# Attention's weighing with V as the stationary operand

### What does this kernel compute?

```python
def forgetting_attention(h, w_in, b_f, w_out):
    proj = h @ w_in
    q, k, v, f_logit = jnp.split(proj, [D_MODEL, 2 * D_MODEL, 3 * D_MODEL], axis=-1)
    ...
        s = jnp.einsum('bhqd,bhkd->bhqk', qb, k, preferred_element_type=jnp.float32) * scale
        s = s + cb[..., :, None] - c[:, :, None, :]
        ...
        p = jax.nn.softmax(s, axis=-1).astype(v.dtype)
        return jnp.einsum('bhqk,bhkd->bhqd', p, v)
    ...
    return o @ w_out

def reference(...):
    for i in range(DEPTH):
        h = rms_norm(x, mixer_norm_w[i])
        if i % N_MIXERS == 0:
            x = x + forgetting_attention(...)
        else:
            x = x + spatial_gating_mixer(...)
        x = x + swiglu_ffn(rms_norm(x, ffn_norm_w[i]), ffn_w_in[i], ffn_w_out[i])
    return rms_norm(x, final_norm_w)
```

### What was edited?

The weighing goes by pairs of heads: V's 64 columns of a head are the stationary operand in one half of the array's columns, ET moves with 128 columns, and the output comes as features by tokens, so the transposes of the output are gone. The inverse sums, one for each token and head, are spread over the features by products with the identity (`spread_inverse`), copied by ScalarE, and multiplied in by VectorE. The last `ao` item is split instead of plain, the high slots are laid out anew, and the order around the last heads changes.

```diff
--- before.py
+++ after.py
@@ -72,7 +72,7 @@
 PIECED = [0, 1, N_ITEMS - 2, N_ITEMS - 1]
 
 WHOLE = FIRST["su"]
-PLAIN = [FIRST["ao"] + 2, FIRST["ao"] + 3, *range(WHOLE, N_ITEMS)]
+PLAIN = [FIRST["ao"] + 2, *range(WHOLE, N_ITEMS)]
 SPLIT_AT = []
 _split = 0
 for _n in range(N_ITEMS):
@@ -111,11 +111,18 @@
     return sum(1 for m in range(n + 1) if m not in PIECED and m not in PLAIN) + len(before)
 
 
-HI_SLOT, HI_AFTER = {}, {}
-for _n in range(WHOLE):
-    HI_SLOT[_n] = _n % 2 if FIRST["k"] <= _n < FIRST["ao"] else _n % HI_SLOTS
-    HI_AFTER[_n] = max([m for m in HI_SLOT if m < _n and m not in PLAIN and HI_SLOT[m] == HI_SLOT[_n]], default=-1)
-HI_AFTER[FIRST["ao"] + 6] = HI_AFTER[FIRST["ao"] + 7] = FIRST["ao"] - 1
+def high_slot(n):
+
+    if n < FIRST["k"]:
+        return n % HI_SLOTS
+    if n < FIRST["ao"] + 2:
+        return n % 2
+    return 2 if n < FIRST["in0"] else (0, 1, 3, 2)[n % HI_SLOTS]
+
+
+HI_SLOT = {n: high_slot(n) for n in range(WHOLE) if n not in PLAIN}
+HI_AFTER = {n: max([m for m in HI_SLOT if m < n and HI_SLOT[m] == HI_SLOT[n]], default=-1) for n in HI_SLOT}
+HI_AFTER[FIRST["ao"] + 3] = HI_AFTER[FIRST["in0"] + 2] = FIRST["ao"] - 1
 
 
 
@@ -200,7 +207,7 @@
         room_at["own"] = top[0] - 8 * KD * P
         wt = place("wt", [P, KD, P])
         q_tok = at("q_tok", [P, D], F32, top[0] - 4 * D)
-        o_tok = at("o_tok", [P, D], F32, top[0] - 4 * D)
+        oN = at("oN", [P, PAIRS, P], F32, top[0] - 4 * D)
         ident = place("ident", [P, P])
         ones = place("ones", [P, P])
         fold = place("fold", [P, OWN])
@@ -222,8 +229,7 @@
         xl = place("xl", [P, KD, T], F32R)
         values_at = top[0]
         V = place("V", [P, 2, TT, BLK])
-        oT = at("oT", [P, KD // 2, 2, P], F32R, values_at)
-        o_plain = at("o_plain", [P, KD // 2, P], F32, values_at + 4 * KD * P)
+        oT = at("oT", [P, PAIRS, 2, P], F32R, values_at)
         x_in = at("x_in", [P, KD, T], F32, top[0] - 4 * TT * D)
 
         qz = place("qz", [P, PAIRS, 2, 2, P], F32R)
@@ -334,7 +340,8 @@
         k_done, k_scaled, kh_done, kl_done = sem("k_done"), sem("k_scaled"), sem("kh_done"), sem("kl_done")
         s_done, s_shifted, e_done = sem("s_done"), sem("s_shifted"), sem("e_done")
         e_turned, et_ready, pv_done = sem("e_turned"), sem("et_ready"), sem("pv_done")
-        o_ready, o_turned, oh_done, ol_done = sem("o_ready"), sem("o_turned"), sem("oh_done"), sem("ol_done")
+        sums_inverted, inverse_spread, inverse_copied = sem("sums_inverted"), sem("inverse_spread"), sem("inverse_copied")
+        o_ready, oh_done, ol_done = sem("o_ready"), sem("oh_done"), sem("ol_done")
 
         half_out = sem("half_out")
         x1_done, x1_sq, x1_turned = sem("x1_done"), sem("x1_sq"), sem("x1_turned")
@@ -391,8 +398,8 @@
         block = ctx.enter_context(nc.Block())
 
 
-        HI_AT = {1: 10, 5: 11, 9: 12, 13: 13}
-        LO_AT = {2: 10, 6: 11, 10: 12, 14: 13}
+        HI_AT = {1: 10, 5: 11, 9: 12, 14: 13}
+        LO_AT = {2: 10, 6: 11, 10: 12, 15: 13}
 
         def loads_before(n):
 
@@ -637,13 +644,17 @@
             def turned_copy(h):
                 act.wait_ge(e_turned, h + 1)
 
-                ge(act, pv_done, h - 1)
+                ge(act, pv_done, h // 2)
                 nc.scalar.activation(ET[:, h % 2, :], bank[4 + h % 2][:, :], ACT.Copy).then_inc(et_ready, 1)
 
+            def inverse_copy(b):
+                act.wait_ge(inverse_spread, b + 1)
+                nc.scalar.activation(oN[:, 4 * b:4 * b + 4, :], quad(bank[2 * b]), ACT.Copy).then_inc(inverse_copied, 1)
+
             def out_high(b):
-                act.wait_ge(o_turned, b + 1)
-                out_ = o_plain[:, :, :] if b else oT[:, :, 0, :]
-                nc.scalar.activation(out_, quad(bank[2 * b]), ACT.Copy).then_inc(oh_done, 1)
+                act.wait_ge(o_ready, b + 1)
+                r = slice(0, 4) if b == 0 else slice(6, 8)
+                nc.scalar.activation(oT[:, r, 0, :], oN[:, r, :], ACT.Copy).then_inc(oh_done, 1)
 
             keys_high(0, (0, 1))
             for h in range(H):
@@ -665,11 +676,14 @@
                 if h in HI_AT:
                     hi(HI_AT[h])
                 if h == H - 4:
+                    inverse_copy(0)
+                if h == H - 3:
                     out_high(0)
             turned_copy(H - 1)
-            hi(16)
+            inverse_copy(1)
+            hi(15)
             out_high(1)
-            for n in (17, 18):
+            for n in (16, 17, 18):
                 hi(n)
 
             def features_high(n, norm):
@@ -962,18 +976,24 @@
             keys_low(0)
             queries_low(1)
 
+            def inverted(b):
+
+                r = slice(8 * b, 8 * b + 8)
+                dve.wait_ge(e_done, 8 * b + 8)
+                nc.vector.reciprocal(rinv[:, r], rsum[:, r]).then_inc(sums_inverted, 1)
+
             def normalised(b):
 
-                r = slice(8 * b, 8 * b + 8)
-                dve.wait_ge(pv_done, 8 * b + 8)
-                chained(nc.vector.reciprocal(rinv[:, r], rsum[:, r]))
-                nc.vector.tensor_tensor(o_tok[:, b * BLK:(b + 1) * BLK].rearrange("p (h d) -> p h d", d=HD),
-                                        bank[6 + b].rearrange("p (h d) -> p h d", d=HD),
-                                        rinv[:, r].unsqueeze(2).broadcast_to([P, 8, HD]), ALU.mult).then_inc(o_ready, 1)
-
-            def out_low():
-                dve.wait_ge(oh_done, 1)
-                nc.vector.tensor_tensor(oT[:, :, 1, :], quad(bank[0]), oT[:, :, 0, :].bitcast(F32), ALU.subtract)\
+                dve.wait_ge(pv_done, 4 * b + 4)
+                dve.wait_ge(inverse_copied, b + 1)
+                r = slice(4 * b, 4 * b + 4)
+                nc.vector.tensor_tensor(oN[:, r, :], quad(bank[6 + b]), oN[:, r, :], ALU.mult)\
+                    .then_inc(o_ready, 1)
+
+            def out_low(b):
+                dve.wait_ge(oh_done, b + 1)
+                r = slice(0, 4) if b == 0 else slice(6, 8)
+                nc.vector.tensor_tensor(oT[:, r, 1, :], oN[:, r, :], oT[:, r, 0, :].bitcast(F32), ALU.subtract)\
                     .then_inc(ol_done, 1)
 
             dve.wait_ge(mask_loaded, 16)
@@ -981,7 +1001,7 @@
                 if h % 2 == 1 and h < H - 1:
                     keys_scaled((h + 1) // 2)
                 if h == 10:
-                    normalised(0)
+                    inverted(0)
                 dve.wait_ge(s_done, h + 1)
 
                 ge(dve, e_done, h - 1)
@@ -992,8 +1012,13 @@
                 if h in LO_AT:
                     lo(LO_AT[h])
                 if h == H - 4:
-                    out_low()
+                    normalised(0)
+                if h == H - 3:
+                    out_low(0)
+            inverted(1)
             normalised(1)
+            lo(15)
+            out_low(1)
             lo(16)
             lo(17)
 
@@ -1303,21 +1328,25 @@
                     ins = nc.tensor.transpose(quad(bank[4 + h % 2])[:, j, :], E[:, h % 2, j * P:(j + 1) * P], ident[:, :])
                 ins.then_inc(e_turned, 1)
 
-            def weigh(h):
-
-                pe.wait_ge(et_ready, h + 1)
+            def weigh(p):
+
+                pe.wait_ge(et_ready, 2 * p + 2)
                 for j in range(TT):
-                    ins = nc.tensor.matmul(bank[6 + h // 8][:, h % 8 * HD:(h % 8 + 1) * HD],
-                                           ET[:, h % 2, j * P:(j + 1) * P], V[:, h // 8, j, h % 8 * HD:(h % 8 + 1) * HD],
-                                           start=j == 0, stop=j == TT - 1)
+                    for a in range(2):
+                        h = 2 * p + a
+                        ins = nc.tensor.matmul(quad(bank[6 + p // 4])[MINE[a], p % 4, :],
+                                               V[:, h // 8, j, h % 8 * HD:(h % 8 + 1) * HD],
+                                               ET[:, a, j * P:(j + 1) * P], start=j == 0, stop=j == TT - 1)
                 ins.then_inc(pv_done, 1)
 
-            def turn_out(b):
-                pe.wait_ge(o_ready, b + 1)
+            def spread_inverse(b):
+                pe.wait_ge(sums_inverted, b + 1)
                 for i in range(4):
-                    ins = nc.tensor.transpose(quad(bank[2 * b])[:, i, :], o_tok[:, (4 * b + i) * P:(4 * b + i + 1) * P],
-                                              ident[:, :])
-                ins.then_inc(o_turned, 1)
+                    for a in range(2):
+                        h = 8 * b + 2 * i + a
+                        ins = nc.tensor.matmul(quad(bank[2 * b])[MINE[a], i, :], rinv[:, h:h + 1].broadcast_to([P, HD]),
+                                               ident[:, :], start=True, stop=True)
+                ins.then_inc(inverse_spread, 1)
 
             def deep_part(n, b0, lhs, k0, first, last, k, b):
 
@@ -1363,15 +1392,14 @@
                 if k == 1:
                     used(ins)
 
-            def attention_out_plain(i):
-                n = FIRST["ao"] + i
+            def attention_out_plain():
```

(38 more changed lines are left out.)

### Where does the old version spend its time?

The page is one execution under the profiler, slowest core; times in us unless marked ns, Lnnn a source line. Parts: engine busy times, 40 slices in busy tenths (PEclk is TensorE's granted clock), DMA queues, the critical chain, the costliest instruction groups (busy, mean ns, idle before and its releaser), DMA issues.

```text
span 418.9 us, 4868 instructions; the slowest of 8 cores (413.9 to 418.9 us)
## 1 busy us (share of the span) xinstructions
PE 397.5 (95%) x1894; PEld 276.4 (66%) x1894; DVE 223.9 (53%) x268; ACT 214.9 (51%) x276; POOL 43.6 (10%) x42
## 2 busy tenths in 40 slices
PE   8999999999999899999999999989999899997674
PEld 8878878788888776788888887764543444442222
DVE  2896568763564537899888888794100300000004
ACT  5846257676554746987787777843120412112002
POOL 2431000321111100000000000155050000000000
PEclk9999999999999969999999999999999999999997
DMA  7999999952220959999899999999999999999960
GB/s 194 329 324 331 329 311 321 335 171 102 100 102 0 300 165 289 273 327 314 275 300 334 338 334 332 335 310 347 333 338 334 341 336 325 342 325 334 341 216 25
DMA packets 19801, 116.31 MB, mean 278 GB/s; under 512 B 2610, under 2 KB 3011, under 8 KB 6724
## 3 DMA queue, kind: packets, MB, share of 16 engines
q1 hardware_dynamic: 19040, 114.89, 83.7%
q10 hardware_dynamic: 740, 1.12, 1.0%
HBM read 115.75 MB, written 0.26 MB: 277 GB/s over the span
## 4 chain that ended last, share of the span: by engine, by line
PE 75%; DMA 10%; DVE 8%; ACT 4%; issue 2%; SPq 1%; ACTq 0%; DVEq 0%
PE bank L1171 15%; PE bank L1173 14%; PE bank L1172 14%; PE bank L1478 11%; DMA raw<-w_out 8%; PE bank L1489 5%; PE bank L1499 3%; PE bank L1310 3%; DMA x_in<-x_all 2%; PE bank L1371 2%; DVE wl L819 1%; ACT wh L556 1%; PE bank L1303 1%; DVE wl L831 1%; DVE wl_queries L831 1%
## 5 line engine op out<-in xcount | busy, mean ns | idle before, releaser
L831 DVE TENSOR_TENSOR wl<-raw,wh 128x2048 fp32r<-128x2048 f32 x24 | 54.7, 2287 | 7.6 <-ACT wh L556 7.3
L556 ACT ACTIVATE wh<-raw 128x2048 fp32r<-128x2048 f32 x24 | 45.8, 1915 | 8.1 <-PE bank L1173 5.5
L1478 PE MATMUL bank<-raw,h_own 128*64 128x512 f32 x192 | 45.1, 601 | 1.2 <-DVE h_own L857 1.2
L831 DVE TENSOR_TENSOR wl<-raw,high 128x2048 fp32r<-128x2048 f32 x15 | 34.2, 2287 | 3.9 <-ACT high L556 3.9
L1110 DVE TENSOR_TENSOR xT<-xT,bank 128x256 f32<-128x256 f32 x4 | 1.7, 420 | 56.5 <-PE bank L1555 56.5
L556 ACT ACTIVATE high<-raw 128x2048 fp32r<-128x2048 f32 x15 | 28.7, 1918 | 4.4 <-PE bank L1173 4.4
L1171 PE MATMUL bank<-wl,hT 128*128 128x512 f32 x68 | 27.7, 407 | 0.6 <-DVE wl L831 0.5
L1124 DVE TENSOR_TENSOR aT<-bank,sg 128x128 f32<-128x128 f32 x11 | 3.2, 291 | 46.8 <-ACT sg L793 46.8
L1478 PEld LDWEIGHTS bank<-raw,h_own 128*64 128x64 f32 x192 | 12.4, 136 | 21.7 <-issue 19.5
L1171 PE MATMUL bank<-xl,wh 128*128 128x512 f32 x64 | 26.4, 412 | 0.0
L1173 PE MATMUL bank<-wh,hT 128*128 128x512 f32 x64 | 25.3, 396 | 0.0
(11 more groups left out here) (256 smaller groups left out, 851.1 us busy)
## 6 DMA issues: line engine op xcount, KB each, us to landing
raw<-w_in SPq DMA_DIRECT2D x30, 1024.0 KB, 20.2
raw<-w_out SPq DMA_DIRECT2D x15, 1024.0 KB, 9.4
raw<-w_su SPq DMA_DIRECT2D x7, 1024.0 KB, 13.9
raw_high<-w_in SPq DMA_DIRECT2D x6, 1024.0 KB, 11.1
raw<-w_q SPq DMA_DIRECT2D x4, 1024.0 KB, 24.0
raw<-w_k SPq DMA_DIRECT2D x4, 1024.0 KB, 27.3
raw<-w_ao SPq DMA_DIRECT2D x4, 1024.0 KB, 15.7
raw<-w_sv SPq DMA_DIRECT2D x4, 1024.0 KB, 11.6
```

Of the source, the lines that this page charges most:

```text
L556: nc.scalar.activation(hi_of(n), raw_of(n), ACT.Copy).then_inc(w_hi, 1)
L831: nc.vector.tensor_tensor(lo_of(n), raw_of(n), hi_of(n).bitcast(F32), ALU.subtract).then_inc(w_lo, 1)
L1478: ins = nc.tensor.matmul(bank[b][side(kk % 2), :], h_own[:, kk, :], piece(raw_of(n), k), start=kk < 2, stop=kk >= KD - 2)
```

### How fast was the old version?

| | before |
|---|---|
| time, median of 3 runs | 419.82 us (418.23 to 437.79) |
| the profiled execution | 421.17 us, span of its slowest core 418.9 us |
| TensorE busy | 397.5 us (95%) |
| VectorE, ScalarE, GpSimd busy | 223.9, 214.9, 43.6 us |
| DMA, mean | 278 GB/s, 116.31 MB |

### Did it help?

Run time went down by 1.0%.

The change makes the kernel a little faster: 416.57 us against 420.11 us, medians of six runs each. The ratio is 0.9895, with a 95% interval of 0.986 to 0.9931. By the ratio that is 4.4 us (2.9 to 5.9), by the medians 3.5, and the slowest cores of the two profiles are 4.4 us apart. Forecast were 4.8 us; the make-up came out otherwise. One of the six runs of before and two of after took 432 to 438 us (in those of after two cores had a mean granted clock of 0.92 to 0.93), and the ratio leaves these out.

A forecast was written before the change was run, and what follows sets the result against it. TensorE was taken to set the time in the head loop, with VectorE and ScalarE about half free and DMA mostly idle. Gains of 3.2 + 0.5 + 1.5 - 0.5 = 4.7 us gave 415 us, range 410.5 to 419.5.

The forecast's parts named there:

- The halves of the array overlap: Weighing in the head loop: 128-column records in alternating halves take 65 ns each, 1.04 us a pair instead of 1.68.
- 3.2 us net before the keys end: Head loop: six pairs weighed before the keys end save 3.8 us, the spread of the inverses costs 0.6 more.
- 1.5 us net from the tail: Behind the last turn: 11.0 us of work at full clock against 15.2 before, most of the 3.4 clock loss recurring.
- Most of the clock's loss again, as TensorE would wait longer for the last exponentials: Behind the last heads: most of about 3.4 us lost to the lower granted clock was expected to recur.
- 0.5 us given back by the extra split of the last item: Residual behind the attention: an extra split on VectorE may hold it up by 0.5 us.
- 0.5 us from moving a split past head 13: Behind the keys: last exponentials hang on ScalarE and VectorE; moving one split past head 13 gives perhaps 0.5 us.
- The stream of weights moves with TensorE: After the attention: later buffers are freed by TensorE's progress, so the weight stream moves with it; no separate size given.
- the sum of 4.7 us: Whole kernel: the forecast gain, 3.2 + 0.5 + 1.5 - 0.5 us.

### Why was the prediction right on the time and wrong on its make-up?

The main cause of the measured difference is twofold. First, in the attention, from the first head's scores to the first transpose of the attention's result, TensorE has 3.1 us less to do: busy 75.3 us instead of 78.4 on core 0. New waits take 1.6 us of that, so an ordinary core is 1.5 us faster (78.3 us instead of 79.8). The faster weighing brings this: with a pair's records ordered head by head the kernel took as long as before (ratio 1.0002). Second, in the kernel before the granted clock of single cores falls from 1.00 to 0.50 behind the last heads and costs up to 3.2 us in the profile; no core of the changed kernel fell. The time is that of the slowest of eight, so it counts: core 7 of before took 83.0 us for the attention, against 78.2 after. That the 3.5 to 4.4 us between the timed runs are these two is read from one profile of each kernel. On a later chip the cores at full clock were 3.1 us apart, again more than 1.5.

In what follows the loop goes from the first head's scores to the last head's, and the tail from there to the first transpose of the result.

- **The halves of the array overlap: right.** The forecast was 65 ns a record and 1.04 us a pair instead of 1.68; the trace has 1.02 us, 64 ns a record. That the alternation does it was shown by ordering the records head by head: at a clock of 0.81 a pair then takes 1.79 us instead of 1.22. The Trainium skill, "TensorE: Matmul & The Clock Gate", Part 3, says that products with few output columns run concurrently in different column groups of the array. The trace agrees, with 76 ns a record alternating against 112 ns head by head.
- **3.2 us net before the keys end: right in size, not in all its terms.** From the first scores to the last key product, core 7 takes 54.2 us instead of 57.3, 3.1 less. The sum had six pairs in place of twelve heads there; by the code it is five pairs in place of eleven, so one head's weighing of 0.84 us only moved behind the keys. The spread of the inverses cost 1.02 us against 0.44 for the transposes, as forecast. The whole loop is 3.4 us shorter, 59.5 us instead of 62.9. Behind the keys, half an output item of 1.5 us moved out of it, and a wait of 1.2 us for the low part of the last keys came in, which the sum had at nothing.
- **1.5 us net from the tail: this step failed.** The forecast set 11.0 us of work behind the last transposes of exponentials against 15.2 us on core 7, of which it put down 3.4 to the low clock, and expected most of these 3.4 again. Up to the first transpose of the result it took 13.3 us on cores 0, 3 and 7; in the kernel before it was 15.2 on core 7, but 12.0 on cores 0 and 3, whose clock had not fallen. So on an ordinary core this stretch grew, and its whole tail went from 16.9 to 18.8 us. 1.1 to 1.2 us of that is a new wait: the last inverse sums must now be ready before the spread, and VectorE has a split of 2.29 us ahead of them. With that split cut to 32 of its 2048 columns the tail was 17.6 or 17.7 us. Most of the other 0.7 us is that the last transposes begin 5.0 to 5.1 us after the last scores instead of 4.5, as TensorE now has two half items to compute there instead of one.
- **Most of the clock's loss again, as TensorE would wait longer for the last exponentials: wrong.** That wait, 1.4 us in the kernel before, is gone. No full-clock core of the changed kernel or of its variants fell in the tail, 0 of 20. What brings the fall about in the kernel before was shown in part: with five more products in place of the 1.4 us wait for the last exponentials, 0 of 8 cores fell instead of 5 of 12, and these eight are one execution. The wait alone is not enough, since seven of those twelve had it and kept the clock, and the changed kernel waits 1.2 and 1.1 us in the same stretch. What tells the cases apart stays open.
- **0.5 us given back by the extra split of the last item: about right.** Made plain again, the item costs TensorE eight records of 0.43 us, 3.44 us, instead of twelve of 0.233, 2.8, yet the tail stays at 18.7 to 18.8 us at full clock. Split, the first transpose of the residual waits 0.5 us for VectorE; plain, it does not. At 0.81 plain is 1.0 us longer.
- **0.5 us from moving a split past head 13: not borne out.** The 1.4 us wait for the last exponentials is gone, but the last transposes begin later all the same, and the moved split on VectorE now stands ahead of the last reciprocal, which makes the 1.1 us wait. No run puts the split alone back, so what the move is worth stays open.
- **The stream of weights moves with TensorE: right.** Between the attention and the own-token stage both kernels take 123.1 to 123.7 us, so what the attention saves is kept.

That the sum of 4.7 us came so close is in part luck. On core 7 the loop fell by 3.5 us and the tail by 1.3, near the 3.2 and 1.5, but in the tail two errors of the forecast met: some 2.7 us of clock loss that did not come again, and 13.3 us where it had 11.0. On the six ordinary cores the tail was forecast 3.4 us too short, and the whole gain is 1.5 us.

### What carries over to other kernels?

Before a stage's time is read as its cost, look at that stage on all cores: the slowest core's profile may hold a fall of the clock that its neighbours lack, and the end is the slowest of eight. Products with 64 output columns should alternate between the halves of the array, record by record; when all of one half came first, a pair's weighing kept only 0.17 of its 0.74 us (at a clock of 0.81), and the kernel's gain was gone. When a transpose of a result is replaced by a product of its scales, the scales come onto TensorE's path earlier, so their short instruction (here a reciprocal of 0.20 us) belongs ahead of long work in its engine's queue (here a split of 2.29 us). A stage that is cut at one instruction should be checked for work that moved across the cut: here 1.5 us of products did, and loop and tail are only comparable as a sum.

### What was not expected of the hardware?

- Cores of one run differ in their granted clock: in the profile of the changed kernel on another chip cores 0, 1, 4 and 5 had 1.00 in the whole attention and cores 2, 3, 6 and 7 had 0.81, with loops of 59.5 and 67.2 us for the same instructions. On another chip all eight had 0.81.
- At 0.81 the change is worth more on each core, 3.2 us (90.3 to 87.1) instead of 1.5. From the first to the last head's scores it is 5.0 us less instead of 3.4, and behind them 1.8 more, much as at full clock. TensorE's busy time falls by 4.5 us instead of 3.1 (core 2 of either kernel), and its idle time grows by 1.2 instead of 1.6. A pair's weighing saves 0.74 us instead of 0.66, eight times, which is 0.6 of the 1.4 us more.
- Five more products of 0.23 us in the wait for the last exponentials took no time in the kernel before: all eight cores kept 1.00, and their attention took 79.8 us, as on the cores that kept the clock without them. That execution took 415.59 us. It can't be set beside the 415.56 to 416.60 us of the changed kernel, which are of another chip: there ordinary cores of before, with the same 79.8 us, have spans of 413.9 to 415.6 us, and here 409.9 to 413.3.
